# Gate units of 512 outputs by 512 inputs in a two-layer hybrid decoder trunk

### Which function is being tuned?

```python
for l in range(DEPTH):
    ...
    proj = h @ w_in[l]                                   # h: 512 x 1024
    z, xbc, dt_raw, q, k, v, gate_s, gate_a = split_cols(proj, IN_PROJ_WIDTHS)   # z: 512 x 2048
    y_ssm = mamba2_branch(z, xbc, dt_raw, ...) @ w_ssm_out[l]
    ...
def mamba2_branch(z, xbc, dt_raw, ...):
    ...
    y = ssd_chunked(xh, dt, a, bm, cm) + d_skip[:, None] * xh
    y = y.reshape(bsz, s, SSM_D_INNER) * jax.nn.silu(z)
    yg = y.reshape(bsz, s, SSM_GROUPS, SSM_D_INNER // SSM_GROUPS)    # 4 groups of 512 channels
    yg = yg * lax.rsqrt(jnp.mean(yg * yg, axis=-1, keepdims=True) + EPS)
    ...
```

### What was edited?

The two gate units of a group are made from the same weights in another cut: each covers all 512 outputs of the group and half of the inputs (four blocks of 128). A matmul then has 512 weight columns as its moving operand, and each of the four token blocks has a bank of its own, which both units of the group add to. A token block is gated when its bank is complete, in the same tick as the part that completes it: ScalarE does the tanh alone, and VectorE reads the bank itself and gives it back. The first gate unit of a layer does token blocks 0 and 1 over both halves of its rows, then blocks 2 and 3. A half unit is loaded by two transfers, one from each of the old units.

```diff
+PART_TICK = [_tick for _tick in range(T_FIRST, T_END) for _ in range(fill_of(_tick))]
+FIRST_GATE = ((0, 0), (0, 1), (1, 0), (1, 1), (0, 2), (0, 3), (1, 2), (1, 3))
+Z_AT = {}
+for _n in range(N_Z // 2 * TB):
+    Z_AT.setdefault(PART_TICK[KB * (U_Z + 2 * (_n // TB) + 1) + TB + _n % TB], []).append(divmod(_n, TB))
...
-        zt = place("zt", [P, 2, UW], F32, r_z)
-        zh = place("zh", [P, 2, UW], F32, r_z + T2)
+        zt = place("zt", [P, 2, S], F32, r_z)
...
+                elif U_Z <= n < U_O:
+
+                    rows = slice((n - U_Z) % 2 * TB + 2 * half, (n - U_Z) % 2 * TB + 2 * half + 2)
+                    for a in range(2):
+                        sp.dma_start(raw[:, slot, TB * half + a:TB * half+TB:2],
+                                     unit_of(l, place_of(n - (n - U_Z) % 2 + a))[:, rows]).then_inc(raw_in[slot][half], 16)
...
+            def gate_tokens(l, n, part):
+
+                slot, late = n % 2, (n - U_Z) % 2
+                half, t = FIRST_GATE[part] if n == U_Z else divmod(part, TB)
+                o = gb[t][:]
+                toks = slice(t * P, (t + 1) * P)
+                if not late and (half, t) == (0, 2):
+                    pe.wait_ge(bank_free[1], freed_at(l, n + 1) - 2)
+                for r in range(2 * half, 2 * half + 2):
+                    k = TB * late + r
+                    hi = w_hi[:, slot, 2 * r:2 * r + 2, :].rearrange("p a n -> p (a n)")
+                    lo = w_lo[:, slot, 2 * r:2 * r + 2, :].rearrange("p a n -> p (a n)")
+                    mm(o, h_hi[:, k, toks], hi, start=k == 0, stop=False)
+                    mm(o, h_lo[:, k, toks], hi, start=False, stop=False)
+                    last = mm(o, h_hi[:, k, toks], lo, start=False, stop=k == KB - 1)
+                if t == TB - 1:
+                    last.then_inc(gemm_done, 1)
+                elif late and half:
+                    last.then_inc(S_["z_done"], 1)
...
-                    if k % (KB // 2) == 0:
+                    if n == U_Z:
+                        if k % 2 == 0 and k < TB:
+                            open_half(l, n, k // 2)
+                    elif k % (KB // 2) == 0:
                         open_half(l, n, k // (KB // 2))
-                    if U_Z <= n < U_O or n == U_Q + 2 or (U_AT <= n < U_AO and AT_UNITS[n - U_AT][0] == "v"):
+                    if U_Z <= n < U_O:
+                        gate_tokens(l, n, k)
+                    elif n == U_Q + 2 or (U_AT <= n < U_AO and AT_UNITS[n - U_AT][0] == "v"):
                         unit_tokens(n % 2, k)
...
-                def tanh_z(n, j):
-                    act.wait_ge(gemm_done, done_at(l, n))
-
-                    act.wait_ge(S_["z_used"], mid_at(l, "z_used", 2 * (n - U_Z) + j) + Z_CREDIT)
-                    src = gb[2 * (n % 2) + j][:].rearrange("p (t n) -> p t n", t=2)
-                    A(zt[:], src, ACT.Tanh, scale=0.5)
-                    A(zh[:], src, ACT.Copy, scale=0.5).then_inc(bank_free[n % 2], 1)
-                    act.drain().then_inc(S_["z_act"], 1)
+                def tanh_z(g, t):
+                    if t < TB - 1:
+                        act.wait_ge(S_["z_done"], mid_at(l, "z_done", 3 * g + t) + 1)
+                    else:
+                        act.wait_ge(gemm_done, done_at(l, U_Z + 2 * g + 1))
+
+                    act.wait_ge(S_["z_used"], mid_at(l, "z_used", TB * g + t) - 1 + Z_CREDIT)
+                    A(zt[:, t % 2], gb[t][:], ACT.Tanh, scale=0.5).then_inc(S_["z_act"], 1)
...
-                    for j in range(2):
-                        for n in since(tick, U_Z, U_O, 1 + j):
-                            tanh_z(n, j)
+                    for g, t in Z_AT.get(tick, ()):
+                        tanh_z(g, t)
...
-                def gate_y(n, j):
-
-                    g, u = divmod(n - U_Z, 2)
-                    dve.wait_ge(S_["z_act"], mid_at(l, "z_act", 2 * (n - U_Z) + j) + 1)
-                    STT(zt[:], zt[:], 1.0, zh[:], ALU.add, ALU.mult)
+                def gate_y(g, t):
+
+                    dve.wait_ge(S_["z_act"], mid_at(l, "z_act", TB * g + t) + 1)
+                    STT(zt[:, t % 2], zt[:, t % 2], 1.0, gb[t][:], ALU.add, ALU.mult).then_inc(bank_free[t // 2], 1)
                     settle()
-                    yv = y_tok[:, g, 2 * j:2 * j + 2, u * UW:(u + 1) * UW]
-                    TT(yv, yv, zt[:], ALU.mult)
+                    yv = y_tok[:, g, t, :]
+                    STT(yv, zt[:, t % 2], 0.5, yv, ALU.mult, ALU.mult)
                     dve.drain().then_inc(S_["z_used"], 1)
...
-                    for j in range(2):
-                        for n in since(tick, U_Z, U_O, 1 + j):
-                            gate_y(n, j)
+                    for g, t in Z_AT.get(tick, ()):
+                        gate_y(g, t)
```

More of the change, by code:

```diff
@@ L170 @@
     ("mid", 1, {"seed": 24, "taps": 24, "tanh": 24, "silu": 24, "decay": 32, "m": 32, "m_used": 16, "xdt": 4, "xd": 4, "dx": 4, "state": 12,
-                "z_act": 16, "z_used": 16, "y_sq": 4, "y_ms": 4, "y_rs": 4, "yn": 16, "y_hi": 16, "y_lo": 16,
+                "z_done": 12, "z_act": 16, "z_used": 16, "y_sq": 4, "y_ms": 4, "y_rs": 4, "yn": 16, "y_hi": 16, "y_lo": 16,
                 "swap": 16, "rope": 16, "v": 4, "mx": 32, "e": 32, "p": 32, "pt": 32, "o_sq": 8, "o_ms": 8, "o_rs": 8,
@@ L375, in build @@
         LO_CREDIT, DONE_CREDIT, BANK_CREDIT, AUX_CREDIT, LAYER_CREDIT = 0, 4, 2, 1, 1
-        SILU_CREDIT, U_CREDIT, ROPE_CREDIT, Z_CREDIT, OUT_CREDIT, X_CREDIT = 4, 4, 2, 1, 2, KB
+        SILU_CREDIT, U_CREDIT, ROPE_CREDIT, Z_CREDIT, OUT_CREDIT, X_CREDIT = 4, 4, 2, 2, 2, KB
         GT_CREDIT = 2
@@ L443, in load @@
                     sp.dma_start(raw[:, slot, ks, P:UW], unit_of(l, 2 + g // 2)[:, ks, cols]).then_inc(raw_in[slot][half], 16)
+                elif U_Z <= n < U_O:
+                    rows = slice((n - U_Z) % 2 * TB + 2 * half, (n - U_Z) % 2 * TB + 2 * half + 2)
+                    for a in range(2):
+                        sp.dma_start(raw[:, slot, TB * half + a:TB * half + TB:2],
+                                     unit_of(l, place_of(n - (n - U_Z) % 2 + a))[:, rows]).then_inc(raw_in[slot][half], 16)
                 else:
@@ L1776, in dve_program @@
                         dve.wait_ge(gemm_done, done_at(l, U_AO + u))
-                        STT(zt[:].rearrange("p a n -> p (a n)"), gate_a[:, 2 * u + j, :], 1.0, gb[c][:], ALU.add, ALU.mult)\
+                        STT(zt[:, 0], gate_a[:, 2 * u + j, :], 1.0, gb[c][:], ALU.add, ALU.mult)\
                             .then_inc(bank_free[u % 2], 1)
                         settle()
-                        TT(mix[:, 2 * u + j, :], mix[:, 2 * u + j, :], zt[:].rearrange("p a n -> p (a n)"), ALU.add)
+                        TT(mix[:, 2 * u + j, :], mix[:, 2 * u + j, :], zt[:, 0], ALU.add)
                         dve.drain().then_inc(S_["mixed"], 1)
```

### Where does the old version spend its time?

How to read it: one execution, slowest core, us unless ns; L and a number is a source line. 1 busy time by engine, 2 the same in 40 slices (tenths; PEclk the granted TensorE clock), 3 DMA queues, 4 the chain that set the end, 5 groups by cost and what they waited for, 6 DMA issues and landing times.

```text
span 2320.9 us, 32138 instructions
## 1 busy us (share of the span) xinstructions
PE 2276.9 (98%) x11808; PEld 1904.2 (82%) x11808; DVE 1404.5 (61%) x2079; ACT 1026.9 (44%) x1882; POOL 1119.2 (48%) x825
## 2 busy tenths in 40 slices
PE   7999999999999999999989999999999999999997
PEld 6888998888778888888878889988877788888886
DVE  7678767566663787877757777613666436422324
ACT  2566653266553352222335666533565434432332
POOL 1466555444444454444435555544444444644442
PEclk9999999999999999999999999999999999999998
DMA  6333336422224336455422433222222232322321
GB/s 253 115 96 117 106 105 191 155 72 73 74 73 157 116 131 218 181 182 187 157 95 92 126 109 101 90 93 93 71 73 74 73 118 91 109 97 95 100 97 49
DMA packets 94124, 267.18 MB, mean 115 GB/s; under 512 B 8528, under 2 KB 35536, under 8 KB 88592
## 3 DMA queue, kind: packets, MB, share of 16 engines
q1 hardware_dynamic: 73776, 237.73, 30.1%
q10 hardware_dynamic: 20192, 27.40, 3.8%
HBM read 260.77 MB, written 4.33 MB: 114 GB/s over the span
## 4 chain that ended last, share of the span: by engine, by line
PE 59%; issue 18%; POOL 8%; POOLq 8%; DVE 3%; DVEq 1%; PEld 1%; DMA 1%; ACTq 1%; ACT 0%; SPq 0%; PEldq 0%
PE gemm L552 13%; PE gemm L554 12%; PE gemm L553 12%; POOL w_lo L1900 8%; POOLq L1902 8%; PE gemm L576 3%; PE gemm L575 3%; PE gemm L577 3%; PE aux L617 3%; PE aux L796 2%; PE aux L726 2%; PE aux L834 2%; PE aux L740 1%; PE aux L735 1%; DMA ada_pe<-stream 1%
## 5 line engine op out<-in xcount | busy, mean ns | idle before, releaser
L1900 POOL TENSOR_TENSOR w_lo<-raw,w_hi 128x512 fp32r<-128x512 f32 x704 | 987.6, 1423 | 1048.4 <-ACT w_hi L949 1040.5
L949 ACT ACTIVATE w_hi<-raw 128x1024 fp32r<-128x1024 f32 x352 | 370.8, 1058 | 675.5 <-PE gemm L554 607.1
L552 PE MATMUL gemm<-h_hi,w_hi 128*128 128x512 f32 x1472 | 590.1, 401 | 0.8 <-issue 0.8
L554 PE MATMUL gemm<-h_hi,w_lo 128*128 128x512 f32 x1472 | 575.5, 391 | 0.0
L553 PE MATMUL gemm<-h_lo,w_hi 128*128 128x512 f32 x1472 | 574.4, 390 | 0.0
L554 PEld LDWEIGHTS gemm<-h_hi,w_lo 128*128 128x128 f32 x1472 | 276.8, 188 | 60.0
L552 PEld LDWEIGHTS gemm<-h_hi,w_hi 128*128 128x128 f32 x1472 | 277.4, 188 | 57.9 <-issue 4.6
L553 PEld LDWEIGHTS gemm<-h_lo,w_hi 128*128 128x128 f32 x1472 | 277.6, 189 | 56.3 <-issue 1.9
L552 PE MATMUL gemm<-op_hi,w_hi 128*128 128x512 f32 x608 | 238.6, 392 | 0.2
L554 PE MATMUL gemm<-op_hi,w_lo 128*128 128x512 f32 x608 | 236.8, 389 | 0.0
L553 PE MATMUL gemm<-op_lo,w_hi 128*128 128x512 f32 x608 | 236.6, 389 | 0.0
(11 more groups left out here) (210 smaller groups left out, 3420.5 us busy)
## 6 DMA issues: line engine op xcount, KB each, us to landing
raw<-stream SPq DMA_DIRECT2D x336, 512.0 KB
ada_late<-stream SPq DMA_DIRECT2D x30, 1024.0 KB, 4.8
seg<-decay_rows ACTq DMA_DIRECT2D x64, 256.0 KB, 3.3
ada_early<-stream ACTq DMA_DIRECT2D x40, 256.0 KB, 3.9
raw<-stream SPq DMA_DIRECT2D x32, 256.0 KB
ada_first<-stream SPq DMA_DIRECT2D x5, 1024.0 KB, 20.3
x<-xT SPq DMA_DIRECT2D x2, 2048.0 KB, 10.3
ada_pe<-stream SPq DMA_DIRECT2D x3, 1024.0 KB, 14.3
```

The costliest lines, as they stand in the source:

```text
L552: mm(o, w_hi[:, slot, k, cols], hi[:, k, :], start=k == 0, stop=False)
L554: last = mm(o, w_lo[:, slot, k, cols], hi[:, k, :], start=False, stop=k == KB - 1)
L949: A(w_hi[:, slot, ks], raw[:, slot, ks], ACT.Copy).then_inc(hi_ready, 1)
L1900: gp.tensor_tensor(w_lo[:, slot, ks], raw[:, slot, ks], w_hi[:, slot, ks].bitcast(F32), ALU.subtract)
```

### How fast was the old version?

| | |
|---|---|
| time, median of 3 | 2323.14 us (2323.01 to 2323.51) |
| the profiled execution's own time | 2322.93 us |
| its span | 2320.9 us |
| TensorE (PE) busy | 2276.9 us (98%) |
| PE weight loads (PEld, overlap PE) | 1904.2 us |
| VectorE (DVE) busy | 1404.5 us (61%) |
| ScalarE (ACT) busy | 1026.9 us (44%) |
| GpSimd (POOL) busy | 1119.2 us (48%) |
| DMA queue of the weights, share of 16 engines | 30.1% |

### What was expected?

TensorE was taken to bound the kernel where the change acts; 10 us less of TensorE, with 1.5 us given back as waiting, gave a forecast of 2314.6 us, range 2312 to 2320.

### Faster or slower?

Change in run time: +0.28%.

The changed kernel takes 2330.09 us (median, 2329.07 to 2333.01), the kernel before 2323.42 us beside it: a ratio of 1.0028 with a 95% interval of 1.0019 to 1.0037. It is slower by 6.7 us.

What follows compares the result with a forecast made beforehand.

Steps and rivals of the forecast that it cites:

- TensorE bounds the stage without a gap: Around the gate units, matmuls follow without a gap: 256-column ones start every 0.120 us, 512-column ones every 0.227 us.
- The gain of 10 us: Gate units: 1536 narrow matmuls at 0.120 us replaced by 768 wide at 0.227 us, 10 us less of TensorE.
- little else stands on TensorE's path: Gate units: ScalarE's copy of the halved gate falls away, VectorE stays at two operations per 512 columns, bytes loaded unchanged.
- 1.5 us of waiting, all of it for banks: Given back at three group turns per layer and the earlier demand for the last convolution unit's banks: 1.5 us in all.
- The turns between groups: Three per layer: next group writes the first bank one or two parts later; contended, banks are late by 1 to 2 us.
- The last convolution unit's banks: Their earlier demand was counted with the group turns, within the 1.5 us in all of waiting.
- the gating operation that now frees a bank would take up to 1.53 us under pressure of GpSimd: VectorE's gating operation in the gate units: 0.69 us, but 1.53 us where GpSimd presses on VectorE.
- The way to the other side: Shared engines wait for TensorE within the tick; eight turns and entries stalling 2 us lose 16 us, ending about 2329 us.

### Why was the prediction wrong?

**The main cause.** The change made the kernel slower because it moved the gating of four token blocks, on VectorE's fixed order of work, ahead of the normed blocks (128 channels of a finished group, normed by VectorE) that TensorE turns for the next projection. TensorE's waits for these blocks rose from 3.2 to 10.0 us, and moving nothing but half of the multiplications by the gate behind the normed block brought these waits to 7.0 us and the time from 2330.1 to 2325.1 us. Of the 5.8 us between the two traces 4.2 us lie in the first layer's gate stage; 1.2 us are the clock in two norms.

**That TensorE bounds the stage without a gap** was the step that failed first. It was read from stretches in the first gate units and just before them, where it holds. Later in the same stage the kernel before already waited 2.3 and 0.9 us for normed blocks, so VectorE's order was the next limit and close by. The prediction gave these waits no price. A faster TensorE reaches these waits earlier, and the change also made them later.

**The gain of 10 us** was of the right kind and a little too large. It took 0.120 us per narrow and 0.227 us per wide matmul from steady stretches, where both are right. Over whole ticks, with the slower first matmuls behind each scan step, they take 0.121 to 0.125 and 0.232 to 0.239 us, and the gain is 0.063 to 0.070 us a part in place of 0.078, 8 to 9 us in all.

**That little else stands on TensorE's path** was wrong in what it counted. It was true of the amount of work: VectorE is busy for 1382.9 us against 1404.5 us. It was wrong on the place of that work. Before, a unit was gated one and two ticks after its end, one half at a time; now up to four blocks are gated in the tick of their last part. In the first stretch where this shows, around 290 us, one block was gated between two normed blocks that were 10.0 us apart, now four, and they are 16.0 us apart.

**1.5 us of waiting, all of it for banks**, was the mis-sized term. The turns between groups cost nothing that the trace shows. The entry behind the last group cost 0.7 us. The last convolution unit's banks, which were named, cost 1.1 and 1.5 us; doing that unit's taps earlier on VectorE took 2.6 us off the time. So the banks cost 3.3 us. The normed blocks, which were not named, cost 6.8 us more than before, and the time was worse than the end of the range by more than 10 us.

**That the gating operation that now frees a bank would take up to 1.53 us under pressure of GpSimd** was wrong too, in the change's favour. It now reads the bank itself, and all 32 executions took 673 to 690 ns, where the old one, with both operands in SBUF, had a median of 1288 ns.

**The way to the other side**, eight stalls of 2 us in which both engines wait for TensorE within the tick, was put at 2329 us; being slower by over 0.2% had a chance of 0.06. It named the right place, VectorE's and ScalarE's fixed order in the tick, but that its time is 1 us from the measured one is luck: its mechanism was only partly right, and the loss was neither eight stalls nor 2 us each. Leaving out the second gating operation, with all waits in the tick kept, brought the time to 2317.4 us and the waits for normed blocks to 0.3 us: what delays them is the work that stands ahead of them. In the busiest tick of layer 0, ScalarE's tanh was also late, behind squares and transfers that it issues (VectorE was idle for 2.96 us before the first of the four blocks); but the kernel before had the same idleness there, 3.51 us, so it is not new. What it alone costs was not tried.

**The clock** was not in the prediction. Behind the longest wait, 3.34 us, TensorE's granted clock fell and eight matmuls started every 0.43 us, about 1.6 us lost; two norms that met the halved clock lost 0.8 us each, behind waits that were as long before. The Trainium skill, "TensorE: Matmul & The Clock Gate", Part 1, says that the gate passes either all or half of the pulses of a 2.4 GHz clock and goes to half when TensorE has been idle; the granted clock of 0.57 in those 4 us and the paces of 0.227 and 0.43 us, nearly one to two, agree.

The sum, from the two traces, whose spans are 7.1 us apart. In the gate stages about 8.5 us are won by the wide matmuls; 6.8 us are lost to normed blocks, 2.6 us to the convolution's banks, 0.7 us to the last bank and 1.6 us to the halved clock behind the long wait. That is 3.2 us lost, where the starts of the same operations show 5.7 us (4.3 us in layer 0, 1.4 us in layer 1). The other 2.5 us were not followed one by one; some of it is lost as TensorE starts again behind a wait (at the wait of 1.82 us it fell back by 1.98 us). Outside the gates the changed kernel was 1.0 us ahead before they began, lost 1.6 us in the two norms, and ended 0.7 us later behind the last norm. Nothing shows that these last three follow from the change; the clock in the opening and the norms differed from kernel to kernel.

With half of the multiplications behind the normed block and the last convolution unit's taps done earlier, the changed kernel took 2320.6 us against 2323.1 us, a ratio of 0.9991 with an interval of 0.9982 to 1.0001. Of the 8 to 9 us that the wide matmuls win, 3.5 us are still spent on waits for normed blocks, 6.7 us against 3.2 us in the kernel before.

### What carries over to other kernels?

An engine that is busy for 98% may be next to a second limit that shows as a few waits of half a microsecond; before pricing a gain on the busy engine, list these waits in the stage of the change and ask whether the change moves their causes earlier or later. When work is tied to an earlier moment on an engine that runs in a fixed order, its price is the delay of whatever stands behind it and is wanted soonest, even if the amount of work falls. Of a step of two operations, only the one that frees the buffer is urgent; the other can be put behind what the critical engine wants next, which took 5.0 us off the time here.

### What did the runs show of the hardware?

VectorE's gating operation with one operand in PSUM took 673 to 690 ns in all 32 executions, of which 14 ran while a GpSimd instruction did, by the timelines. The same step with both operands in SBUF took 679 to 1774 ns before: the 23 executions that took over 750 ns all overlapped a GpSimd instruction, the nine others none. The second gating operation, with both operands in SBUF, took 691 to 1768 ns after; all 15 slow ones overlapped a GpSimd instruction, but so did a few of the fast ones. The Trainium skill, "GPSIMD Engine Reference", Specifications, says that GpSimd shares its SBUF interfaces with VectorE and contends with VectorE instructions that have two SBUF inputs; these rows agree.

TensorE's clock did not fall by the length of the last wait alone. It fell behind a wait of 3.34 us, and in the reordered kernel behind one of 1.68 us, which followed another of 1.27 us a dozen microseconds earlier. It did not fall behind a wait of 1.68 us in the other layer of the same kernel, nor, with the convolution's taps moved as well, behind waits of 1.23 and 1.69 us at the same two places, nor in the kernel before behind one of 1.46 us. Ahead of the norm at the layer's end TensorE waited 3.20 to 3.21 us in all of these kernels, and the sum of eight small matmuls behind it took from 1.05 to 1.87 us.
